# Holding back the first loads of layer one: a chunk is fetched once the chunk two ahead of it has landed

## The chip, the cores and the metric

The kernel runs on one core of a Trainium2 chip. The metric is device time in microseconds (us) of one execution; the runs give a median of 1670.48 us. The engines are named as in the profile: PE is TensorE with its weight loads PEld, DVE is VectorE, ACT is ScalarE, POOL is GpSimd, and SP is SyncE, which here only issues DMAs. An entry with a q behind the engine (SPq, ACTq) is that engine's instruction queue.

## The reference, cut to what matters

The reference is a two-layer streaming encoder on 256 tokens of width 2048 in float32. Each layer normalizes its input, multiplies it with one wide weight matrix, feeds four token mixers, gates and sums their outputs, and projects back:

```python
h = rmsnorm(x, pre_g)                                  # x: (1, 256, 2048)
pr = split_columns(jnp.einsum('bsd,de->bse', h, w_in)) # the input projection
ya = gmlp_branch(...) * silu(a_z);  yb = mla_branch(...) * silu(b_z)
yc = dsa_branch(...)  * silu(c_z);  yd = swa_sink_branch(...) * silu(d_z)
merged = sum(sigmoid(gate_b) * (y_b @ w_branch[b]) for b in range(4))
return x + rmsnorm(merged @ w_out, post_g)
```

Only the first columns of the input projection of the first layer matter here: 256 tokens by 2048 by 502 columns.

## The kernel before, in words

Weights stream through the core in chunks. A chunk of the mixer columns of w_in is two blocks of 128 rows by 502 columns, 502 KB of float32, and eight chunks (CPG = 8) make a group, that is one block of 502 output columns over the whole depth of 2048. There are four slots (SLOTS = 4) each for the tiles raw, w_hi and w_lo, and chunk j uses slot j modulo 4.

A chunk passes through five steps. SP issues the load into raw (`load`, L373), which adds 16 to the semaphore `raw_loaded[slot]` when it has landed. ACT copies raw to w_hi in the reduced format fp32r (`split`, L580). DVE subtracts and leaves the rest in w_lo (`split`, L918). PE runs twelve matmuls on the chunk (`chunk`, L1516 to L1518): two blocks of rows, two halves of the tokens, and three products each, so that the sum has more digits than one fp32r product. The last matmul counts `mm_done`, and ACT may then overwrite that slot of w_hi.

A slot of raw is free once DVE has made w_lo from it. So `load` waits with `lo_seen` for the w_lo of the chunk four ahead, from the fifth chunk on. This holds for the whole kernel.

The first group of layer one is special, since the input has to come in as well. The transposed x arrives in eight pieces of 256 KB, one for each chunk. Piece 0 comes from ACT's queue (L636, L637), and the pieces 1 to 7 from SP (`load_xT`, L381), each just ahead of its chunk. For each chunk ACT multiplies the piece by the norm's gain into lhs (L668) before it makes w_hi, and DVE makes the low part of lhs (L1076) before it makes w_lo. Chunk 0 is loaded in two halves (`load_first`, L386): the first half counts `first_loaded`, the second counts `raw_loaded[0]`.

SP works in program order, and a wait holds everything behind it. In the first group its order is: chunk 0 in halves, then for c from 1 to 7 piece c of x and chunk c. Before piece 2 it waits for the first half of chunk 0, and before piece 3 for the second half. From chunk 4 on, the weight load (not the piece of x ahead of it) waits for a free slot. Behind the first group come the chunks of the second group, with the four 512 KB blocks of x in token order (L406) put between them. ACT sums their squares (L653), and DVE makes the norm's factor rn from those; the drains of the group's result wait for it.

The lines that matter in the first group:

```python
if c > 0:
    if c == 2:
        sp.wait_ge(first_loaded, 16)
    if c == 3:
        sp.wait_ge(raw_loaded[0], 16)
    load_xT(c)
...
load(l, j0 + c + g * CPG, of(w_in, l, KC * c, KC, g0 * MW + g * MW, MW))
```

Of the kernel before, what the change touches and what calls it, by code (L numbers as in the profile page):

```python
# [52 lines left out]
SLOTS = 4  # L53
# [60 lines left out]
def trunk(nc, x, x_t, w_in, a_ln_g, a_w_t, b_q_norm_g, b_kv_norm_g, b_w_uq, b_w_ukv,  # L114
          c_ik_norm_g, d_sinks, w_branch, w_out, post_norm_g, tables, masks, out):
    with ExitStack() as ctx:
# [3 lines left out]
        def sem(name):  # L120
            return ctx.enter_context(nc.semaphore(name))
# [42 lines left out]
        raw_loaded = [sem(f"raw_loaded{s}") for s in range(SLOTS)]  # L164
# [19 lines left out]
        first_x, first_loaded, first_hi, warm = sem("first_x"), sem("first_loaded"), sem("first_hi"), sem("warm")  # L184
# [96 lines left out]
        def load_residual(eng, src, n):  # L281

            c = slice(n * NW, (n + 1) * NW)
            eng.dma_start(area[:, :, c], src[0].rearrange("(t p) d -> p t d", p=P)[:, :, c]).then_inc(res_loaded[n], 16)
# [23 lines left out]
        def _(sp):  # L308
# [56 lines left out]
            def load(l, j, src):  # L365

                slot = slot_of(l, j)
                if j >= SLOTS:
                    lo_seen(sp, l, j - SLOTS)
                elif l > 0:  # L370
                    lo_seen(sp, l - 1, CHUNKS + j - SLOTS)
                moves(l, j)
                sp.dma_start(wslot(raw, slot, src.shape[1:]), src).then_inc(raw_loaded[slot], 16)  # L373

            def of(w, l, k0, nk, c0, n):
                return w[bass.ds(l, 1), k0 * P:(k0 + nk) * P, bass.ds(c0, n)].rearrange("a (k p) n -> p (a k) n", p=P)

            def load_xT(c):

                a, b = KC * c * SEQ, KC * (c + 1) * SEQ  # L380
                sp.dma_start(proj[:, 0, 1024 + a:1024 + b], x_t[:, COLUMNS + a:COLUMNS + b]).then_inc(xt_loaded[c], 16)  # L381

            def load_first(k):

                n = w_shape(0)[1]
                sp.dma_start(wslot(raw, 0, (KC, n))[:, k:k + 1], of(w_in, 0, k, 1, 0, n)).then_inc(  # L386
                    first_loaded if k == 0 else raw_loaded[0], 16)

            for l in range(DEPTH):
                def mix_groups(g0, n, j0):  # L390
                    for g in range(n):
                        for c in range(CPG):
                            if l == 0 and g0 == 0 and g == 0:
                                if c > 0:
                                    if c == 2:
                                        sp.wait_ge(first_loaded, 16)
                                    if c == 3:
                                        sp.wait_ge(raw_loaded[0], 16)
                                    load_xT(c)
                                else:  # L400
                                    load_first(0)
                                    load_first(1)
                                    continue
                            if l == 0 and g0 == 0 and g == 1 and 1 <= c < 5:
                                w = slice((c - 1) * NW, c * NW)
                                sp.dma_start(wide[:, :, w], x[0].rearrange("(t p) d -> p t d", p=P)[:, :, w]).then_inc(x_loaded[c - 1], 16)  # L406
                            load(l, j0 + c + g * CPG, of(w_in, l, KC * c, KC, g0 * MW + g * MW, MW))
                mix_groups(0, LATENT_AT, 0)
                j = LATENT0
                nope, rope = B_HEADS * B_NOPE, B_HEADS * B_ROPE  # L410
                for src in (of(b_w_uq, l, 0, KC, 0, nope), of(b_w_uq, l, KC, KC, 0, nope), of(b_w_uq, l, 0, BKT, nope, rope),
                            of(b_w_ukv, l, 0, KC, 0, nope), of(b_w_ukv, l, 0, KC, nope, B_HEADS * B_V)):
                    load(l, j, src)
                    j += 1
                mix_groups(LATENT_AT, MG - LATENT_AT, LATENT0 + LATENT)
                for g2 in range(GATES // 2):
                    for h in range(2):
                        for c in range(CG):
                            j = GATE0 + h * CG + c + g2 * (2 * CG)
                            if c < CPG:  # L420
                                src = of(w_in, l, KC * c, KC, g2 * (2 * NW) + (MIX + h * NW), NW)
                            else:
                                k0 = KC * (c - CPG)
                                src = w_branch[bass.ds(l, 1), bass.ds(g2 // 2, 1), k0 * P:(k0 + KC) * P,
                                               bass.ds((g2 % 2) * (2 * NW) + h * NW, NW)].rearrange(
                                    "a b (k p) n -> p (a b k) n", p=P)
                            n, rest = divmod(j - (GATE0 + 12 * CG + 5), 5)
                            if rest == 0 and 0 <= n < NG:
                                sp.wait_ge(dve_s.sem, dve_s.at(l, "yD"))
                                if l > 0:  # L430
                                    sp.wait_ge(x_stored, l * (NG * 16))
                                load_residual(sp, out if l > 0 else x, n)
                            load(l, j, src)

                for g in range(NG):
                    for c in range(CPG):
                        load(l, OUT0 + c + g * CPG, of(w_out, l, KC * c, KC, g * NW, NW))

            for t in range(TT):
                for n in range(NG):  # L440
                    c = slice(n * NW, (n + 1) * NW)
# [1475 lines left out]
```

## Time and profile before

| what | value |
|---|---|
| median of three runs | 1670.48 us (1669.16 to 1671.70) |
| span of the profiled execution | 1667.8 us |
| time of its own beside the span | not given; the runs lie 1.4 to 3.9 us above the span |
| PE busy | 1654.4 us (99%) |
| granted TensorE clock, mean | 0.998 |
| DMA moved | 341.45 MB, mean 205 GB/s |

The span runs from the first to the last instruction of the profiled execution. PE is busy nearly all of it, so the places to look at are the short stretches where PE has to wait. The change touches only the first 20 us or so, and the rows below are from there, with one stretch of the later stream (60 to 100 us) for comparison.

### The profile page before, as it was taken

How to read it: one execution, taken by the hardware profiler on the slowest of the kernel's cores; microseconds unless marked ns; L12 is line 12 of the kernel's file. 1: busy time of each engine (PE TensorE's matmuls, PEld its weight loads, DVE VectorE, ACT ScalarE, POOL GpSimd, SP SyncE). 2: the span in 40 equal slices, each digit the busy share in tenths (PEclk: the TensorE clock that was granted, in tenths of full speed). 3: DMA queues.
4: the chain of work that ended last, by engine and by line, in shares of the span. 5: the costliest groups of instructions: out<-in, count | busy, mean ns of one | idle time of the engine just before them, and what ended most of it. 6: DMA issues, size and time to landing. Idle time of an engine off the chain costs nothing.

```text
span 1667.8 us, 20157 instructions
## 1 busy us (share of the span) xinstructions
PE 1654.4 (99%) x7678; PEld 1375.2 (82%) x7678; DVE 1055.8 (63%) x1336; ACT 770.1 (46%) x980; POOL 184.1 (11%) x223
## 2 busy tenths in 40 slices
PE   9999999999999999999999999999999999999997
PEld 7888888888888888888878888888888888888886
DVE  6458657777566555565574595677775665555655
ACT  7454444444444444444454534444444454444442
POOL 1000118520000000000010001194200000000000
PEclk9999999999999999999999999999999999999999
DMA  9765875876967867876576658768669677768663
GB/s 339 216 188 172 217 212 157 209 199 185 234 173 205 223 213 227 223 207 201 175 245 193 192 172 209 217 163 215 173 198 237 177 213 213 210 217 238 193 209 132
DMA packets 313889, 341.45 MB, mean 205 GB/s; under 512 B 156672, under 2 KB 207104, under 8 KB 313536
## 3 DMA queue, kind: packets, MB, share of 16 engines
q1 hardware_dynamic: 311776, 333.38, 69.8%
q0 software_dynamic: 1728, 6.50, 1.4%
q8 instruction: 60, 0.98, 0.2%
q14 instruction: 37, 0.30, 0.1%
q10 hardware_dynamic: 288, 0.28, 0.1%
HBM read 318.07 MB, written 4.19 MB: 193 GB/s over the span
## 4 chain that ended last, share of the span: by engine, by line
PE 98%; DVE 1%; DMA 1%; ACT 0%; issue 0%; SPq 0%; ACTq 0%; DVEq 0%
PE ps L1516 31%; PE ps L1518 31%; PE ps L1517 31%; PE ps L1560 1%; PE ps L1583 1%; DMA raw<-in_w_in_dram 1%; PE ps L1532 1%; PE ps L1759 0%; PE ps L1596 0%; PE ps L1695 0%; PE ps L1694 0%; PE ps L1693 0%; PE ps L1859 0%; PE ps L1857 0%; PE ps L1858 0%; DVE wide L1048 0%
## 5 line engine op out<-in xcount | busy, mean ns | idle before, releaser
L918 DVE TENSOR_TENSOR w_lo<-raw,w_hi 128x1024 fp32r<-128x1024 f32 (+1 forms) x575 | 715.6, 1254 | 545.4 <-ACT w_hi L580 544.0
L580 ACT ACTIVATE w_hi<-raw 128x1024 fp32r<-128x1024 f32 (+1 forms) x585 | 614.9, 1056 | 789.8 <-PE ps L1518 670.6
L1516 PE MATMUL ps<-w_hi,lhs 128*128 128x512 f32 (+1 forms) x2004 | 780.5, 389 | 1.4 <-DVE w_lo L918 1.1
L1517 PE MATMUL ps<-w_lo,lhs 128*128 128x512 f32 (+1 forms) x2004 | 777.1, 388 | 0.0
L1518 PE MATMUL ps<-w_hi,lhs 128*128 128x512 f32 (+1 forms) x2004 | 777.0, 388 | 0.0
L1516 PEld LDWEIGHTS ps<-w_hi,lhs 128*128 128x128 f32 x2004 | 376.1, 188 | 80.7 <-issue 4.6
L1518 PEld LDWEIGHTS ps<-w_hi,lhs 128*128 128x128 f32 x2004 | 376.1, 188 | 75.9
L1517 PEld LDWEIGHTS ps<-w_lo,lhs 128*128 128x128 f32 x2004 | 376.2, 188 | 74.6
L1516 PE MATMUL ps<-w_hi,yT 128*128 128x512 f32 (+1 forms) x280 | 107.2, 383 | 0.0
L1517 PE MATMUL ps<-w_lo,yT 128*128 128x512 f32 (+1 forms) x280 | 107.2, 383 | 0.0
L1518 PE MATMUL ps<-w_hi,yT 128*128 128x512 f32 (+1 forms) x280 | 107.2, 383 | 0.0
L466 POOL TENSOR_TENSOR tmp<-proj,tabs 128x512 f32<-128x512 f32 (+2 forms) x28 | 28.5, 1019 | 344.5 <-DVE proj L1207 271.8
L1518 PEld LDWEIGHTS ps<-w_hi,yT 128*128 128x128 f32 x280 | 52.6, 188 | 10.3
L1517 PEld LDWEIGHTS ps<-w_lo,yT 128*128 128x128 f32 x280 | 52.6, 188 | 10.3
L1516 PEld LDWEIGHTS ps<-w_hi,yT 128*128 128x128 f32 x280 | 52.6, 188 | 10.2
L568 POOL DMA_DIRECT2D proj<-in_post_norm_g_dram x2 | 1.2, 576 | 423.2 <-DVE yT L1412 423.2
L564 POOL TENSOR_TENSOR w_lo<-raw,w_hi 128x1024 fp32r<-128x1024 f32 x10 | 26.0, 2600 | 117.6 <-ACT w_hi L580 117.6
L785 ACT ACTIVATE gate<-ps,rn_half 128x512 f32<-128x512 f32 x60 | 37.5, 677 | 0.0
L1339 DVE SCALAR_TENSOR_TENSOR gate<-gate,ps 128x512 f32<-128x512 f32 x48 | 30.7, 681 | 1.8 <-PE ps L1518 1.8
L619 ACT ACTIVATE area<-ps,nmx 128x128 f32<-128x128 f32 (+2 forms) x64 | 25.2, 418 | 11.9 <-DVE nmx L1281 11.9
L490 POOL DMA_DIRECT2D out_dram<-wide x4 | 2.9, 725 | 248.2 <-DVE wide L1048 248.2
L1343 DVE TENSOR_TENSOR wide<-wide,gate 128x1024 f32<-128x1024 f32 x24 | 29.4, 1225 | 0.8
(193 smaller groups left out, 827.8 us busy)
## 6 DMA issues: line engine op xcount, KB each, us to landing
raw<-in_w_in_dram SPq DMA_DIRECT2D x256, 512.0 KB, 4.8
raw<-in_w_in_dram SPq DMA_DIRECT2D x191, 502.0 KB, 4.5
raw<-in_w_branch_dram SPq DMA_DIRECT2D x64, 512.0 KB, 4.5
raw<-in_w_out_dram SPq DMA_DIRECT2D x64, 512.0 KB, 4.6
raw<-in_b_w_uq_dram SPq DMA_DIRECT2D x6, 512.0 KB, 5.3
proj<-proj SPq DMA_DIRECT2D x96, 32.0 KB, 3.4
wide<-in_x_dram SPq DMA_DIRECT2D x4, 512.0 KB, 7.1
raw<-in_b_w_ukv_dram SPq DMA_DIRECT2D x4, 512.0 KB, 4.9
```

The lines of the kernel that those rows point to most:

```text
L466: pool.tensor_tensor(a, src, c4, ALU.mult)
L564: pool.tensor_tensor(wslot(w_lo, s, n), wslot(raw, s, n), wslot(w_hi, s, n).bitcast(F32), ALU.subtract).then_inc(pool_lo, 1)
L580: act.activation(wslot(w_hi, s, n), wslot(raw, s, n), ACT.Copy).then_inc(hi_done, 1)
L619: last = act.activation(prob[:, at + h * width + first:at + (h + 1) * width], bank(b, a + first, width - first), ACT.Exp, bias=nmx[:, t, h ...
L785: last = act.activation(gate[:, t], bank(t), ACT.Tanh, scale=rn_half[:, t:t + 1])
L918: dve.tensor_tensor(wslot(w_lo, s, n), wslot(raw, s, n), wslot(w_hi, s, n).bitcast(F32), ALU.subtract).then_inc(lo_done, 1)
L1339: last = dve.scalar_tensor_tensor(out=dst, in0=gate[:, t], scalar=1.0, in1=bank(2 + t), op0=ALU.add, op1=ALU.mult)
L1343: last = dve.tensor_tensor(cols, cols, gate[:], ALU.add)
L1516: pe.matmul(o, hi, wh[:, k], start=a, stop=False)
L1517: pe.matmul(o, hi, wl[:, k], start=False, stop=False)
L1518: mm = pe.matmul(o, lo, wh[:, k], start=False, stop=z)
L1532: return pe.transpose(ps[0:n, b, col:col + P], src, ident)
```

## The change

The two waits of the first group are replaced by one rule. Before piece c of x, for c from 2 to 7, SP waits until the weight chunk c-2 has landed:

```diff
                                 if c > 0:
-                                    if c == 2:
-                                        sp.wait_ge(first_loaded, 16)
-                                    if c == 3:
-                                        sp.wait_ge(raw_loaded[0], 16)
+                                    if c >= 2:
+                                        sp.wait_ge(raw_loaded[(c - 2) % SLOTS], ((c - 2) // SLOTS + 1) * 16)
                                     load_xT(c)
```

For c = 2 that is the second half of chunk 0 (instead of the first), for c = 3 it is chunk 1 (instead of chunk 0), and for c = 4 to 7 it is chunk 2 to 5 (instead of no wait). The weight load behind each piece keeps its wait for a free slot. No load, no copy and no matmul is added or taken away.

## Rows read from the trace of the kernel before

**Rows 1.** The page: busy time (share) xinstructions; chain that ended last, by engine.

```profile
PE 1654.4 (99%) x7678; PEld 1375.2 (82%) x7678; DVE 1055.8 (63%) x1336; ACT 770.1 (46%) x980; POOL 184.1 (11%) x223
...
PE 98%; DVE 1%; DMA 1%; ACT 0%; issue 0%; SPq 0%; ACTq 0%; DVEq 0%
```

**Rows 2.** The page, costliest groups: busy, mean ns | idle before it, releaser.

```profile
L1516 PE MATMUL ps<-w_hi,lhs 128*128 128x512 f32 (+1 forms) x2004 | 780.5, 389 | 1.4 <-DVE w_lo L918 1.1
```

**Rows 3.** Timeline, SP's queue: start us, duration us, engine, line, operation, tiles.

```profile
2.12 0.43 SPq L373 DMA_DIRECT2D raw<-in_w_in_dram  x1
4.40 0.33 SPq L381 DMA_DIRECT2D proj<-in_x_t_dram  x1
4.78 0.44 SPq L373 DMA_DIRECT2D raw<-in_w_in_dram  x1
5.36 0.37 SPq L381 DMA_DIRECT2D proj<-in_x_t_dram  x1
5.76 0.45 SPq L373 DMA_DIRECT2D raw<-in_w_in_dram  x1
6.26 0.47 SPq L381 DMA_DIRECT2D proj<-in_x_t_dram  x1
7.46 0.38 SPq L373 DMA_DIRECT2D raw<-in_w_in_dram  x1
```

**Rows 4.** DMA issues of chunks 1, 2, 3, 4: size, us from issue to landing.

```profile
raw<-in_w_in_dram SPq DMA_DIRECT2D x1, 502.0 KB, 5.3
...
raw<-in_w_in_dram SPq DMA_DIRECT2D x1, 502.0 KB, 6.1
...
raw<-in_w_in_dram SPq DMA_DIRECT2D x1, 502.0 KB, 7.1
...
raw<-in_w_in_dram SPq DMA_DIRECT2D x1, 502.0 KB, 7.4
```

**Rows 5.** Timeline, PE: first matmul of chunks 1, 2, 3, 6 and 9.

```profile
9.87 0.47 PE L1516 MATMUL ps<-w_hi,lhs 128*128 128x502 f32 x1 [0.62 <-DVE w_lo L918]
...
13.32 0.47 PE L1516 MATMUL ps<-w_hi,lhs 128*128 128x502 f32 x1 [0.52 <-DVE w_lo L918]
...
16.08 0.39 PE L1516 MATMUL ps<-w_hi,lhs 128*128 128x502 f32 x1
...
24.12 0.39 PE L1516 MATMUL ps<-w_hi,lhs 128*128 128x502 f32 x1
...
32.16 0.39 PE L1516 MATMUL ps<-w_hi,lhs 128*128 128x502 f32 x1
```

**Rows 6.** Timeline, ACT: w_hi of chunks 1, 2, 4 and 7, [idle before, releaser].

```profile
7.44 1.05 ACT L580 ACTIVATE w_hi<-raw 128x1004 fp32r<-128x1004 f32 x1 [0.43 <-DMA raw<-in_w_in_dram]
...
10.90 1.04 ACT L580 ACTIVATE w_hi<-raw 128x1004 fp32r<-128x1004 f32 x1 [1.62 <-DMA raw<-in_w_in_dram]
...
14.89 1.04 ACT L580 ACTIVATE w_hi<-raw 128x1004 fp32r<-128x1004 f32 x1 [0.19 <-DMA raw<-in_w_in_dram]
...
20.95 1.05 ACT L580 ACTIVATE w_hi<-raw 128x1004 fp32r<-128x1004 f32 x1 [0.16 <-DMA raw<-in_w_in_dram]
```

**Rows 7.** Timeline, DVE: w_lo of chunk 2, of chunk 9, of chunks 14 and 15.

```profile
11.97 1.20 DVE L918 TENSOR_TENSOR w_lo<-raw,w_hi 128x1004 fp32r<-128x1004 f32 x1 [1.46 <-ACT w_hi L580]
...
25.98 1.21 DVE L918 TENSOR_TENSOR w_lo<-raw,w_hi 128x1004 fp32r<-128x1004 f32 x1 [1.40 <-ACT w_hi L580]
...
40.53 2.32 DVE L918 TENSOR_TENSOR w_lo<-raw,w_hi 128x1004 fp32r<-128x1004 f32 x2
```

**Rows 8.** Stages: from:to, length, busy of each engine, clock, DMA share, GB/s.

```profile
0.00:10.88 10.88, 8.60 (x27) 4.60 (x28) 5.85 (x13) 5.59 (x10) 0.34 (x6) 1.00 0.84 275
10.88:20.96 10.08, 9.56 (x43) 7.78 (x42) 8.87 (x13) 9.22 (x16) 0.00 (x0) 1.00 1.04 384
60.00:100.00 40.00, 40.00 (x181) 33.60 (x180) 19.39 (x17) 16.60 (x18) 0.00 (x0) 1.00 0.67 193
```

**Rows 9.** DMA issues between 60 and 100 us: count, size, median us to landing.

```profile
raw<-in_w_in_dram SPq DMA_DIRECT2D x15, 502.0 KB, 4.5
```

## The prediction

> **What bounds the kernel now.** I read the page's busy shares first and the chain that ended last second: PE is busy for 1654.4 us of the span of 1667.8 us, and 98% of the chain is PE [rows 1]. So the kernel is a stream of matmuls, and a change to loads can only act where PE stands still for want of a chunk. The costliest groups say how often that is: the first matmul of a chunk (L1516) had 1.4 us of idle time ahead of it in all its 2004 instances, 1.1 us of that for w_lo [rows 2]. PE's timeline shows where: 0.62 us ahead of chunk 1 and 0.52 us ahead of chunk 2, both in the first group of layer one [rows 5]. From chunk 2 on, PE keeps its own pace: chunk 3 starts at 16.08, chunk 6 at 24.12 and chunk 9 at 32.16, which is 2.68 us a chunk [rows 5].
>
> Behind those two gaps stands the DMA. ACT waited 0.43 us for chunk 1 and 1.62 us for chunk 2 [rows 6]. The landing times follow from issue plus time to landing [rows 3, 4]: chunk 1 at 2.12 + 5.3 = 7.42, chunk 2 at 4.78 + 6.1 = 10.88, chunk 3 at 5.76 + 7.1 = 12.86, chunk 4 at 7.46 + 7.4 = 14.86. Chunk 7 is taken up at 20.95, right as it lands [rows 6], so the last three came 2.03 us apart. The stages show the DMA engines full from 10.88 to 20.96, at 384 GB/s [rows 8]: a chunk with its piece of x is 758 KB, 0.776 MB, and 0.776/384 GB/s is 2.02 us. So in this stretch the DMA runs faster than PE eats (2.03 against 2.68 us a chunk), and what the first two chunks lack is latency, not rate.
>
> **The change, part by part.**
>
> *The waits as instructions.* Two go, six come, all on SP. SP's piece of x at 5.36 follows the wait that it stands behind without a visible price beyond some 0.05 us [rows 3]; four more are 0.2 us of SP, which is not on the chain. Cost 0, at most 0.2 us.
>
> *Piece 2 and chunk 2.* They move from behind the first half of chunk 0 to behind the second half: piece 2 from 4.40 to 5.36, chunk 2 from 4.78 to 5.76 (what piece 3 and chunk 3 do today [rows 3]). They are 0.98 us later in the queue. But until 7.42 the engines are still on chunk 1, so the two stand in line either way. Cost between 0 (the line hides it) and +0.98 us (no line, chunk 2 is on the path to PE directly: landed 10.88, w_hi 10.90 to 11.94, w_lo 11.97 to 13.17, PE 13.32 [rows 5 to 7]). I take 0: the landing of chunk 1 at 7.42 lies 2 us behind the new issue.
>
> *Piece 3 and chunk 3.* They wait for chunk 1 (7.42): 5.36 becomes about 7.45, and 5.76 about 7.85. Chunk 2 is still in line until 10.88, so these find a queue with work too. Chunk 3 has 16.08 - 2.4 = 13.7 as its latest landing (2.4 us is what lay between chunk 2's landing and PE), and landed at 12.86: 0.8 us to spare.
>
> *Chunks 4 to 7.* New waits on chunks 2 to 5. Piece 4 goes from 6.26 to 10.93, chunk 4 from 7.46 to 11.35, and the rest accordingly. At most two chunks with their pieces are now in flight. Call pair time the time from the moment the wait clears to the landing of the weight chunk. The landing of chunk c is then that of chunk c-2 plus one pair time, while PE takes 5.36 us for two chunks. So the pair time decides, and 5.4 us is the point from which it costs anything. No row shows it in this state. Lower bound: 4.0 us, two chunks at the queue's pace of 2.03 us, if one of 16 engines is always the late one and never runs dry. Upper bound: 7.5 us, the pair of chunk 3 today (5.36 to 12.86 [rows 3, 4]), which includes standing in a long line. The nearest row is the later stream, where under two loads are in flight and the DMA is at 193 GB/s [rows 8]: a 502 KB load lands 4.5 us after issue [rows 9]. With 0.4 us for the piece's issue ahead of it and 0.68 us for its 256 KB at 384 GB/s that makes 5.6 us.
>
> With 5.6 us for chunks 4 to 7 and today's landings for 2 and 3: chunk 4 lands at 10.88 + 5.6 = 16.48, ready at 18.88, where PE comes free at 18.76: +0.12 us. Chunk 5 lands at 18.46, ready at 20.86, PE at 21.56: hidden. Chunk 6 lands at 22.08, ready at 24.48, PE at 24.24: +0.24. Chunk 7 lands at 24.06, ready at 26.46, PE at 27.16: hidden. The sum is +0.36 us. The same arithmetic gives 0 at 5.4 us or less, +1.2 us at 6.0, +2.2 us at 6.5, and +6.1 us at 7.5 (there chunk 2 is late as well).
>
> *What is queued behind.* SP's second group with the four blocks of x comes later by what chunk 7 loses, 24.06 against 20.96, 3.1 us. Chunk 9's w_lo is done at 27.19, and PE starts on it at 32.16 [rows 5, 7]: 5.0 us of cover. The x blocks lead to the norm's factor, behind which ACT and DVE make chunk 14; its w_lo is done at about 40.53 + 2.32/2 = 41.7 [rows 7], and PE would want it at 32.16 + 5 x 2.68 = 45.6, so 3.9 us of cover. Both hold; beyond a pair time of about 6 us the second begins to give way.
>
> The Trainium skill, "DMA: Bandwidth & Descriptors", section "Rules for kernel authors", advises to issue a DMA early and wait on it late so that its fixed setup overlaps; this change does the reverse for chunks 4 to 7, and by that advice the slower rival below, 1672.7, would be the result. The section "Queues, rings and completion order" of the same page says that on each DMA engine descriptors are consumed in ring order; by that rule a load issued later takes nothing away from an earlier one, so the gain named below would be nil and the time that of the forecast. The trace agrees so far: chunks 1 to 4 land in the order of issue [rows 3, 4].
>
> **Sum.** +0.36 us on a span of 1667.8 gives 1668.2; the runs' median lies 2.7 us above the span, so I carry the difference to the median: 1670.48 + 0.36 = 1670.8.
>
> **The rivals.**
>
> *Gain: the early chunks land sooner.* By 10.88 the DMA had moved 10.88 x 275 = 2.99 MB [rows 8], while all that was issued up to chunk 2 is three chunks of 502 KB, three pieces of 256 KB and 20 KB of gain columns, 2294 KB or 2.35 MB. So 0.64 MB of later loads (piece 3 and most of chunk 3) had gone ahead of the last bytes of chunk 2. If that was sharing, holding them back gives chunk 2 its bytes up to 0.64/384 GB/s = 1.7 us sooner, and PE's gap of 0.52 us goes; chunk 1 can gain at most ACT's 0.43 us. Together -0.95 us: 1669.5. Against it: landings in order of issue look like a queue whose 16 engines run unevenly, some already on chunk 3 while one lags on chunk 2. Then holding back idles the early ones and speeds up nobody. And the held-back loads now reach the queue at 8.5 or so, which is when today's engines get to them.
>
> *Slower: two in flight are too few.* The pair time comes out at 6.0 to 7.0 us, since two pairs at once load the DMA more than the later stream does (a pair each 2.8 us is 277 GB/s against 193). Then PE waits at chunks 4 and 6, and the price at 6.5 us is +2.2: 1672.7. It decides from 5.4 us on, and from about 7 us the loss is over 0.2%. For it speaks that every load of the first chunks takes 5.3 to 7.4 us [rows 4]; against it that these stood in line, which the waits remove.
>
> *The change does nothing.* The new waits would have to be met when SP comes to them. They are not: piece 4 was issued at 6.26, chunk 2 landed at 10.88 [rows 3, 4]. What may be is that all of it is hidden to the last 0.1 us; that is the forecast's own lower end, 1670.5.
>
> **How the numbers follow.** The forecast (0 to +0.9 us, 1670.5 to 1671.4) gets 0.60, the slower rival 0.24, the gain 0.16. The runs of the kernel before scatter by -1.3 to +1.2 us around their median, which is more than the forecast's own effect. The range goes from the gain with part of that scatter, 1668.7, to the slower rival with the same, 1673.5; outside it I leave pair times near 7 us and odd scatter, 2 in 10 at most. A measurement of this kernel can tell about 0.2%, 3.3 us, from no change. Faster by more than that would need three times the idle time that PE has here: 0.02, for scatter. Slower by more needs a pair time of 7 us or a failing cover at chunk 14: 0.07. That leaves 0.91 for within 0.2%.
>
> **What would show it right or wrong.** Right: SP's piece 4 at about 10.9 us and not at 6.3; DMA share below 1 in the stretch from 10 to 20 us; chunk 4 landing at 15 to 17 us; PE's idle time ahead of L1516 still 1 to 2 us in total, with the gap ahead of chunk 2 of about 0.5 us still there and small new ones at most ahead of chunks 4 and 6. The gain would show as chunk 2 landing at 9 to 10 us. The slower rival would show as gaps of 0.5 us and more ahead of chunks 4 and 6, with DMA waits in front of ACT's w_hi. I would be wrong in kind if a gap appeared where none of this reaches, behind 50 us, or if chunk 2 itself landed a microsecond later because it had been first in line for want of rivals.

## The result

The changed kernel takes 1673.37 us (median of 21 runs, 1671.63 to 1675.63); the kernel before takes 1670.78 us (21 runs, 1668.96 to 1673.12). The ratio is 1.0015, 95% interval 1.0009 to 1.0021: 2.6 us slower. The span of the profiled execution grows from 1667.8 to 1670.9 us, by 3.1 us. In every run on record the time lies 1.7 to 1.9 us above the run's own span; the 1.4 to 3.9 us in the table of the kernel before compares several runs with the span of one execution.

First the page of the changed kernel, busy times and the group of first matmuls (its line is L1514 now, since the diff took two lines away):

```profile
PE 1656.3 (99%) x7678; PEld 1376.6 (82%) x7678; DVE 1057.5 (63%) x1336; ACT 770.6 (46%) x980; POOL 183.7 (11%) x223
...
L1514 PE MATMUL ps<-w_hi,lhs 128*128 128x512 f32 (+1 forms) x2004 | 780.6, 390 | 2.6 <-DVE w_lo L916 2.3
```

PE's idle time for w_lo has gone from 1.1 us [rows 2] to 2.3 us, but it is in other places. The timeline of SP's queue shows that the waits bind as the diff says (start us, duration, line): piece 4 is now issued at 10.52, not 6.26 [rows 3].

```profile
5.33 0.33 SPq L381 DMA_DIRECT2D proj<-in_x_t_dram  x1
5.71 0.44 SPq L373 DMA_DIRECT2D raw<-in_w_in_dram  x1
7.40 0.33 SPq L381 DMA_DIRECT2D proj<-in_x_t_dram  x1
7.77 0.43 SPq L373 DMA_DIRECT2D raw<-in_w_in_dram  x1
10.52 0.33 SPq L381 DMA_DIRECT2D proj<-in_x_t_dram  x1
10.89 0.43 SPq L373 DMA_DIRECT2D raw<-in_w_in_dram  x1
```

In this profile the first group itself loses almost nothing. ACT takes up chunk 2 at 10.52 (10.90 before), chunk 4 at 15.05 (14.89) and chunk 7 at 22.07 (20.95) [rows 6], and PE starts chunk 6 at 24.30 (24.12) [rows 5]:

```profile
10.52 1.05 ACT L578 ACTIVATE w_hi<-raw 128x1004 fp32r<-128x1004 f32 x1 [0.43 <-DMA raw<-in_w_in_dram]
...
15.05 1.05 ACT L578 ACTIVATE w_hi<-raw 128x1004 fp32r<-128x1004 f32 x1 [0.40 <-DMA raw<-in_w_in_dram]
...
22.07 1.05 ACT L578 ACTIVATE w_hi<-raw 128x1004 fp32r<-128x1004 f32 x1 [0.31 <-DMA raw<-in_w_in_dram]
```

The loss stands 20 us later. PE's timeline shows the first matmul of chunk 6, and that of chunk 13 with a gap ahead of it:

```profile
24.30 0.39 PE L1514 MATMUL ps<-w_hi,lhs 128*128 128x502 f32 x1
...
44.19 0.49 PE L1514 MATMUL ps<-w_hi,lhs 128*128 128x502 f32 x1 [0.96 <-DVE w_lo L916]
```

Before, chunk 13 started four chunks after chunk 9, at 32.16 + 4 x 2.68 = 42.88 [rows 5], as its own row says: 1.3 us lost here.

```profile
42.88 0.39 PE L1516 MATMUL ps<-w_hi,lhs 128*128 128x502 f32 x1
```

The chain of waits of this stretch in the changed kernel says what led there (start us, duration, what):

```profile
26.17 11.69 DMA raw<-in_w_in_dram
37.88 1.05 ACT w_hi L578
38.95 1.20 DVE w_lo L916
40.37 0.25 DVE ms L1081
...
42.21 0.36 DVE nt L939 x2
43.02 1.12 DVE w_lo L916
44.19 0.49 PE ps L1514
```

It begins with the load of chunk 12, issued at 26.17, which took 11.7 us to land. Its w_lo, then the norm's factor (the small DVE steps), then the w_lo of chunk 13 follow on DVE in that order, and PE waits for the last. In the kernel before the same three points were earlier (ACT's w_hi of chunk 12, DVE's w_lo of chunks 12 and 13):

```profile
33.44 1.04 ACT L580 ACTIVATE w_hi<-raw 128x1004 fp32r<-128x1004 f32 x1 [0.44 <-DMA raw<-in_w_in_dram]
...
34.52 1.21 DVE L918 TENSOR_TENSOR w_lo<-raw,w_hi 128x1004 fp32r<-128x1004 f32 x1 [1.50 <-ACT w_hi L580]
...
38.75 1.20 DVE L918 TENSOR_TENSOR w_lo<-raw,w_hi 128x1004 fp32r<-128x1004 f32 x1
```

Chunk 12 is taken up 4.4 us later than before, chunk 13's w_lo is done 4.2 us later (44.13 against 39.95), and 42.88 - 39.95 = 2.9 us of that was covered. The stages say where the DMA time went: length, busy of each engine, clock, DMA share, GB/s, first of the changed kernel, then the third stretch of the kernel before.

```profile
0.00:10.88 10.88, 9.19 (x22) 5.20 (x23) 5.81 (x13) 6.07 (x11) 0.34 (x6) 1.00 0.82 267
10.88:20.96 10.08, 10.08 (x47) 8.46 (x46) 8.20 (x13) 8.29 (x14) 0.00 (x0) 1.00 0.95 317
20.96:30.00 9.04, 9.04 (x42) 7.61 (x41) 5.61 (x6) 5.16 (x9) 0.00 (x0) 1.00 1.02 343
```

```profile
20.96:30.00 9.04, 9.04 (x42) 7.58 (x42) 5.70 (x7) 6.46 (x12) 0.05 (x1) 1.00 1.02 368
```

By 30 us the changed kernel has moved 10.88 x 267 + 10.08 x 317 + 9.04 x 343 = 9.20 MB, the kernel before 10.19 MB [rows 8]. The missing 0.99 MB is 2.6 us of a DMA that runs at 384 GB/s. Most of it, 0.68 MB, is lost in the second stretch, where the DMA share falls from 1.04 [rows 8] to 0.95. Another 0.23 MB is lost in the third, where the share is 1.02 in both kernels and only the rate is lower; why is not shown. From 30 to 35 us both DMAs are full, with the second group, the blocks of x and POOL's tables, so nothing is made good there:

```profile
30.00:35.00 5.00, 5.00 (x24) 4.20 (x23) 1.31 (x2) 3.46 (x7) 1.24 (x2) 1.00 1.04 383
```

```profile
30.00:35.00 5.00, 5.00 (x24) 4.21 (x23) 1.88 (x3) 4.00 (x10) 1.20 (x2) 1.00 1.05 386
```

Only from 35 to 45 us does the changed kernel move more than the kernel before, by 0.5 MB. I call this the debt.

Nearly all the rest of the 3.1 us is one gap of 1.36 us at 1217.86, in layer two, where nothing of the change reaches. The timelines of POOL, DVE and PE there, first of the changed kernel, then of the kernel before (which had no gap):

```profile
1214.33 2.39 POOL L562 TENSOR_TENSOR w_lo<-raw,w_hi 128x1024 fp32r<-128x1024 f32 x1 [7.79 <-ACT w_hi L578]
1214.47 3.33 DVE L916 TENSOR_TENSOR w_lo<-raw,w_hi 128x1024 fp32r<-128x1024 f32 x1
1217.86 0.50 PE L1514 MATMUL ps<-w_hi,lhs 128*128 128x512 f32 x1 [1.36 <-DVE w_lo L916]
```

```profile
1213.12 3.43 POOL L564 TENSOR_TENSOR w_lo<-raw,w_hi 128x1024 fp32r<-128x1024 f32 x1 [8.00 <-ACT w_hi L580]
1213.07 1.22 DVE L918 TENSOR_TENSOR w_lo<-raw,w_hi 128x1024 fp32r<-128x1024 f32 x1
```

DVE's subtraction takes 1.22 us when it starts just ahead of POOL's, and 3.33 us when it starts just behind it. The two starts lie 0.14 us apart in the first pair and 0.05 us in the second. The same pair comes once in each layer, at about 385 and 1215 us. I call it the lottery. Without knowing it, the profile's 3.1 us would be read as one effect.

### The profile page after: what moved, and what is told of

It is laid out like the page before. It is cut to its first block, busy times and chain, and to the rows that moved or that the text cites. A ratio compares the mean times of both kernels' runs of the same rounds, so it can differ in the third digit from the quotient of the medians.

```text
span 1670.9 us, 20157 instructions
## 1 busy us (share of the span) xinstructions
PE 1656.3 (99%) x7678; PEld 1376.6 (82%) x7678; DVE 1057.5 (63%) x1336; ACT 770.6 (46%) x980; POOL 183.7 (11%) x223
## 4 chain that ended last, share of the span: by engine, by line
PE 95%; DVE 2%; DMA 2%; issue 1%; ACT 0%; SPq 0%; DVEq 0%; ACTq 0%
PE ps L1514 30%; PE ps L1516 30%; PE ps L1515 30%; DMA raw<-in_w_in_dram 2%; PE ps L1558 1%; PE ps L1581 1%; DVE w_lo L916 1%; PE ps L1530 1%; DVE proj L1308 0%; PE ps L1757 0%; PE ps L1594 0%; PE ps L1693 0%; PE ps L1692 0%; PE ps L1691 0%; PE ps L1857 0%
## 5 line engine op out<-in xcount | busy, mean ns | idle before, releaser
L1514 PE MATMUL ps<-w_hi,lhs 128*128 128x512 f32 (+1 forms) x2004 | 780.6, 390 | 2.6 <-DVE w_lo L916 2.3
L1514 PEld LDWEIGHTS ps<-w_hi,lhs 128*128 128x128 f32 x2004 | 376.2, 188 | 82.0 <-DVE w_lo L916 3.7
L1514 PE MATMUL ps<-w_hi,yT 128*128 128x512 f32 (+1 forms) x280 | 107.2, 383 | 0.0
L1514 PEld LDWEIGHTS ps<-w_hi,yT 128*128 128x128 f32 x280 | 52.6, 188 | 10.2
L1515 PEld LDWEIGHTS ps<-w_lo,yT 128*128 128x128 f32 x280 | 52.6, 188 | 10.2
L465 POOL TENSOR_TENSOR tmp<-proj,tabs 128x256 f32<-128x256 f32 (+2 forms) x28 | 30.1, 1076 | 0.0
```

The costliest lines, as they stand in the source:

```text
L465: pool.tensor_tensor(b[:, :, 0], src[:, :, 1], s3, ALU.mult)
L1514: pe.matmul(o, hi, wh[:, k], start=a, stop=False)
L1515: pe.matmul(o, hi, wl[:, k], start=False, stop=False)
```

## The experiments

Three theories. **Debt**: as above, the waits on chunks 4 to 7 starve the DMA, and the price is paid at chunk 13. **Early**: the loss arises in the first group, where chunks come late, as the prediction had it. **Chance**: the change costs nothing, and the difference is scatter, the lottery above all.

**Only one part of the change, and other depths.** In this cut, <chunk c-2 landed> stands for the wait on that chunk as the change writes it.

```diff
# e1_first_two                       # e2_from_four: the old waits, and
+if c in (2, 3):                     +if c >= 4:
+    sp.wait_ge(<chunk c-2 landed>)  +    sp.wait_ge(<chunk c-2 landed>)
# e3_three_ahead: c == 2 as before   # e4_one_ahead
+if c >= 3:                          +if c >= 2:
+    sp.wait_ge(<chunk c-3 landed>)  +    sp.wait_ge(<chunk c-1 landed>)
```

> Only chunks 2 and 3 are held back (until chunk 0 and chunk 1 have landed); chunks 4 to 7 go as in the kernel before. Debt theory (DMA time lost while chunks 4 to 7 are held back stays in the queue, reaches the blocks of x and the norm's factor, and stops PE at chunk 13): the DMA stays full from 11 to 21 us at some 380 GB/s, chunk 13 starts without a gap, chunk 2 lands near 10.5, and the time is that of the kernel before, -0.5 to +0.2 us. Early theory (the loss arises in the first group, where chunks come late): if chunks 2 and 3 are the late ones, half of the loss or more is here, +1 us or more. Chance theory (scatter: the slow first matmuls, the stall in layer two): +1 to +3 us, as with the full change.

> The old waits ahead of chunks 2 and 3, and the new ones for chunks 4 to 7. Debt theory: the whole loss is here, +2 to +3 us against the kernel before, with the DMA at 310 to 330 GB/s from 11 to 21 us, chunk 12 landing at 37 to 38 us and a gap of 1 us or more ahead of chunk 13. Early theory: gaps of 0.3 us and more ahead of chunks 4 and 6. Chance theory: not told from the full change.

> From chunk 3 on a load waits for the chunk three ahead instead of two (chunk 2 as before). Debt theory: with three in flight the DMA is nearly full, 360 GB/s or more from 11 to 21 us; the debt stays under the 2.9 us of cover at chunk 13, no gap there, and the time is within 0.7 us of the kernel before. Early theory: also no loss, and no change of the rate is needed for it. Chance theory: +1 to +3 us.

> From chunk 2 on a load waits for the chunk right ahead of it, so that one chunk and its piece of x are in flight. Each then takes its whole time alone, some 4.3 to 4.8 us, against 2.68 us that PE takes for a chunk. Early theory and debt theory both: gaps of 1.5 to 2 us ahead of each of chunks 3 to 7, some +10 us in the first group. Debt theory: PE's delay there covers the debt of about the same size, chunk 13's gap is under 3 us, and the sum is +10 to +14 us. Chance theory: no forecast.

Measured against 1671.00 us of the kernel before in the same group of runs: e1 1671.67 (1.0005, interval 0.9996 to 1.0014), e2 1672.27 (1.0008, 0.9999 to 1.0016), e3 1670.75 (1.0000, 0.9987 to 1.0013), e4 1682.51 (1.0066, 1.0054 to 1.0079). Only e4 is clear of the scatter, +11.5 us, inside its forecast. By the medians e1's +0.7 us is more than debt theory allowed it, and e2's +1.3 us less than it asked for. One run of e3 took 1680.47 us, and two later ones of the kernel before 1677.48 and 1679.05; no profile shows such a run, and the cause is open. The profiles tell more. The stage from 10.88 to 20.96 of e1, e2, e3 and e4:

```profile
10.88:20.96 10.08, 10.08 (x46) 8.23 (x45) 9.35 (x14) 8.97 (x16) 0.00 (x0) 1.00 1.03 375
```

```profile
10.88:20.96 10.08, 10.08 (x47) 8.47 (x46) 7.91 (x12) 7.25 (x13) 0.00 (x0) 1.00 0.94 321
```

```profile
10.88:20.96 10.08, 10.08 (x46) 8.46 (x46) 9.91 (x15) 9.12 (x15) 0.00 (x0) 1.00 1.05 381
```

```profile
10.88:20.96 10.08, 7.63 (x32) 5.50 (x31) 5.49 (x9) 4.95 (x7) 0.00 (x0) 1.00 0.51 163
```

The waits on chunks 4 to 7 alone (e2) starve the DMA as the whole change does (321 and 317 GB/s); without them (e1) or three deep (e3) it stays full. And of these only e2 has the gap at chunk 13, with no gap ahead of chunks 4 and 6:

```profile
43.45 0.50 PE L1518 MATMUL ps<-w_hi,lhs 128*128 128x502 f32 x1 [0.95 <-DVE w_lo L920]
```

That speaks for debt against early. The run times could not say it: e1's profile showed the lottery lost in both layers (here the first),

```profile
386.52 0.50 PE L1514 MATMUL ps<-w_hi,lhs 128*128 128x512 f32 x1 [1.39 <-DVE w_lo L916]
```

and the 27 runs of the kernel before fall into three heaps, 1669.0 to 1669.4, 1670.8 to 1671.1 and 1672.3 to 1673.2, some 1.7 us apart: none, one or two draws lost.

**The same without the lottery.** In all the kernels that follow, the chunk at stake is no longer POOL's; DVE makes its w_lo right behind the one it collided with:

```diff
-POOL_LO = [..., GATE0 + 3 * CG, GATE0 + 3 * CG + 2, GATE0 + 3 * CG + 5]
+POOL_LO = [..., GATE0 + 3 * CG, GATE0 + 3 * CG + 2]
...
                     if G == 3:
+                        splits(l, j + 5, j + 6)
                         select("sel1", 1, 4, 6)
...
-                        splits(l, j + 5, j + 8)
+                        splits(l, j + (6 if G == 3 else 5), j + 8)
```

> The kernel before, but in gate group 3 of each layer the sixth chunk's w_lo is made by DVE, ahead of a piece of its selection, instead of by POOL. Lottery theory (two places at 386 and 1215 us where DVE and POOL both want to make a w_lo at the same moment; when POOL is first, DVE's takes 3.3 to 3.4 us instead of 1.2 and PE loses 1.6 us): the steps of 1.6 us between the runs vanish, all runs lie within 0.7 us of each other, near the fastest runs of the kernel before, 1669.2. If it is wrong, the runs still scatter over 1669 to 1673.

> The changed kernel with the same edit in gate group 3. Debt theory: 1.2 to 1.6 us slower than the kernel before with that edit, all of it at chunk 13, whose gap is the only large one of the first 50 us. Chance theory (the change itself costs nothing, and the 2.6 us are the lottery and the slow first matmuls): within 0.3 us of it. If the change costs its full 2.6 us without the lottery, both are wrong.

> Only chunks 2 and 3 held back, with the edit in gate group 3. Debt theory: no debt, no gap at chunk 13, and chunk 2 a little earlier: 0.3 to 0.8 us faster than the kernel before with that edit, near 1668.5. Early theory: slower than it.

> The changed kernel with the edit in gate group 3, and the four blocks of x of the second group half as large (256 KB each; the norm's factor is made from half of the columns, so this part of the computation is left out). Debt theory: 1 MB less to move is 2.7 us at 384 GB/s, the debt fits under the cover at chunk 13, the gap there goes, and it is as fast as the kernel before with the edit or up to 0.7 us faster. Early and chance theory: no faster than the changed kernel with the edit.

| kernel, all with this edit | median us | lowest to highest of 11 runs |
|---|---|---|
| n_before | 1669.16 | 1668.88 to 1670.38 |
| n_after | 1671.59 | 1670.26 to 1672.70 |
| n_first_two | 1670.11 | 1669.03 to 1670.64 |
| n_after_half_x | 1669.96 | 1669.16 to 1670.41 |

The heaps are gone: ten of the eleven runs of n_before lie in 1668.88 to 1669.44. So the lottery is shown as the source of the steps. And the change costs 2.4 us without it: chance has fallen. The runs of n_after still scatter over 2.4 us, which the lottery does not explain. Debt's forecast was too small (1.2 to 1.6), so debt at chunk 13 as I had stated it was not the whole of it, and n_first_two went against it: holding back chunks 2 and 3 alone costs 0.95 us, where I expected a gain. n_after's profile has a gap of 1.43 us ahead of chunk 2 and one of 0.96 us ahead of chunk 13:

```profile
14.10 0.47 PE L1515 MATMUL ps<-w_hi,lhs 128*128 128x502 f32 x1 [1.43 <-DVE w_lo L916]
...
45.37 0.49 PE L1515 MATMUL ps<-w_hi,lhs 128*128 128x502 f32 x1 [0.96 <-DVE w_lo L916]
```

Halving the blocks of x takes away 1.6 of the 2.4 us, and the gap at chunk 13 is no longer in that profile, where chunk 12 is taken up at 34.56 us instead of 39.12. It leaves 0.8 us over n_before, where debt theory expected none, and a gap of 1.08 us ahead of chunk 2. What was open: whether the two parts stand by themselves, and whether halving x gains something of its own.

**Each part alone, the other sharer, and the control.** n_from_four and n_three_ahead are e2 and e3 with the edit above; the third moves POOL's tables; the two with half blocks leave out half of the sum of squares:

```diff
# n_after_late_consts
-pool.wait_ge(mm_done, SLOTS + CPG)
+pool.wait_ge(mm_done, SLOTS + 2 * CPG)
# n_before_half_x, and n_after_half_x
-w = slice((c - 1) * NW, c * NW)
+w = slice((c - 1) * NW, (c - 1) * NW + NW // 2)
...
-last = squares(i, slice(i * NW, (i + 1) * NW))
+last = squares(i, slice(i * NW, i * NW + NW // 2))
```

> With the edit in gate group 3: the old waits ahead of chunks 2 and 3, the new ones for chunks 4 to 7 only. The loss of 2.4 us (1671.59 against 1669.16) has so far one part that halving the blocks of x removes (1.6 us) and one that holding back chunks 2 and 3 alone brings (0.9 us). Debt theory, two parts: this kernel shows the first part alone, +1.2 to +1.8 us, 1670.4 to 1671.0, with the gap ahead of chunk 13. If holding back 4 to 7 costs all of it whatever happens to chunks 2 and 3: 1671.3 to 1671.9. If the part of chunks 2 and 3 was scatter of the run, also the latter.

> With the edit in gate group 3: chunk 2 as in the kernel before, from chunk 3 on a load waits for the chunk three ahead. Without the lottery's edit chunk 2 landed at 9.76 here, 1.1 us earlier than in the kernel before, and the DMA stayed full (381 GB/s from 11 to 21 us). If that is the rule and not one run's luck: PE's gap ahead of chunk 2 goes, no debt, 0.3 to 0.8 us faster than 1669.16, 1668.4 to 1668.9. If it was luck: 1669.0 to 1669.4.

> The changed kernel with the edit in gate group 3, and POOL's loads of masks, tables, position weights and gains (some 1.2 MB, issued at 29 us) held back by one group of chunks, to 51 us. They share the DMA engines with the late chunks and blocks of x. Debt theory: chunk 12 lands at 35 to 36.5 us instead of 37.9 to 39.1, the gap ahead of chunk 13 shrinks by 1 us or more, and the time is 1669.8 to 1670.6 against 1671.59. If the debt is only a matter of SP's own queue: no change, 1671.3 to 1671.9.

> Control: the kernel before with the edit in gate group 3 and the four blocks of x half as large (the norm's factor from half of the columns; this part of the computation is left out). There is no gap ahead of chunk 13 to remove, so debt theory expects 1669.0 to 1669.4, the same as with whole blocks (1669.16). If halving the blocks gains 0.5 us or more here too, the 1.6 us that it gained in the changed kernel are not the debt.

| kernel, all with the edit | median us | lowest to highest of 11 runs |
|---|---|---|
| n_from_four | 1670.79 | 1670.04 to 1671.33 |
| n_three_ahead | 1669.33 | 1669.02 to 1669.89 |
| n_after_late_consts | 1670.35 | 1669.91 to 1670.97 |
| n_before_half_x | 1669.11 | 1668.94 to 1669.51 |

These four and the four above come from two groups of runs, in which the kernel before had medians of 1669.96 and 1669.49 us. The control stands: half blocks gain nothing where there is no debt (1669.11 against 1669.16), so the 1.6 us that they gained in the changed kernel are debt. The waits on chunks 4 to 7 alone cost 1670.79 - 1669.11 = 1.7 us, as expected. Those on chunks 2 and 3 cost 0.95 us; together 2.6 us, and n_after measured 2.4. POOL's tables out of the way give 1.2 us back, and the gap at chunk 13 shrinks; but chunk 12 is taken up at 37.27 us, not at 35 to 36.5 as expected, and the kernel before was not run with the tables moved. The first matmul of chunk 13 in n_from_four, then in n_after_late_consts:

```profile
43.72 0.49 PE L1519 MATMUL ps<-w_hi,lhs 128*128 128x502 f32 x1 [0.95 <-DVE w_lo L920]
```

```profile
43.52 0.49 PE L1515 MATMUL ps<-w_hi,lhs 128*128 128x502 f32 x1 [0.26 <-DVE w_lo L916]
```

The sum of 2.6 us should not be read as two prices that add up. In seven of the eight profiles of kernels with this edit the span less the start of chunk 13 is 1625.0 to 1625.1 us, in n_before's it is 1625.4 us: what the variants gain or lose is settled by when PE starts chunk 13. And in all six profiles with a gap there, e4's among them, PE starts it 6.25 to 6.31 us after ACT takes up chunk 12, whatever PE did before; so the gap at chunk 2 in n_after is not added to the one at chunk 13. The waits on chunks 2 and 3 act there through the debt: n_after had moved 8.8 MB by 30 us, n_from_four 9.7 MB, and chunk 12 is taken up at 39.12 against 37.47 us. Where there is no gap at chunk 13, as in n_first_two and n_after_half_x, the late start of chunk 2 is carried on to it.

n_three_ahead is no faster than n_before (+0.2 us on the control). The early chunk 2 of e3's profile was not luck of one run, though: in the four profiles with the old waits for chunks 2 and 3 and later loads held back (e2, e3, n_from_four, n_three_ahead) ACT takes up chunk 2 at 9.8 to 10.2 us, in the three with all the old waits (the kernel before, n_before, n_before_half_x) at 10.2 to 11.2. But it takes up chunk 1 at 7.6 to 8.1 us instead of 7.3 to 7.6, and PE, which starts chunk 1 later, gains no time by it. Why chunk 1 comes later is open.

n_before and n_three_ahead are the versions that came out below both kernels: ratios to the kernel before 0.9993 (0.9984 to 1.0002) and 0.9991 (0.9980 to 1.0001). Both intervals touch 1, and by the medians of the same group of runs the gain is 0.3 and 0.6 us; so a gain is likely and not shown, and it would be that of the edit in gate group 3.

## Why the prediction was right, and where it was not

The time lies in the range, and the sign is the forecast's. The size is not: +0.36 us forecast, +2.6 measured, +2.4 without the lottery. That the time lies in the range is in part luck: the range was kept wide for the slower rival and the scatter, and the loss came by neither. By its steps:

- *What bounds the kernel* held. PE's 98% of the chain and its few gaps were the right place to look.
- *The waits bind*: piece 4 at 10.52, forecast 10.93. The rival that nothing happens is out.
- *The pair time* was taken as 5.6 us. In the changed kernel's profile it was 4.5 us for chunk 4 (10.52 to 14.99: issue 10.89 plus 4.1 to landing), 5.2 for chunk 5, 4.9 for chunk 6. All are under the 5.4 us from which PE would wait, and there is no gap ahead of chunks 4 and 6. So the term of +0.36 us is 0. (The sum was also wrong in itself: with PE already 0.12 us late at chunk 4, chunk 6 adds only another 0.12, so 5.6 us gives +0.24.) And the slower rival's mechanism is not what happened, though its +2.2 us is close to the result. The right size came out of the wrong place.
- *The step that failed* is "What is queued behind": "the x blocks lead to the norm's factor, behind which ACT and DVE make chunk 14 ... so 3.9 us of cover. Both hold". DVE's order has the w_lo of chunk 13, not 14, behind the norm, and its cover was 2.9 us, less than the 3.1 us of delay that I had forecast. (A failing cover there was named, as a way to lose over 0.2%.) And I sized the delay as the lateness of chunk 7 (3.1 us forecast, 1.1 us measured) and carried it on unchanged. It grew to 4.4 us at chunk 12: the second group, the blocks of x and POOL's tables all came into a DMA that was already full. Halving the blocks of x and moving the tables each took more than a microsecond of it away.
- *Piece 2 and chunk 2*, cost between 0 and +0.98 us, taken as 0: measured +0.95 us by times in n_first_two, which holds back chunk 3 as well, taken as hidden too. That this is close to the bound's other end need not be its mechanism: SP issues chunk 2 at 5.61 us there, 0.7 to 1.2 us later than in the profiles with all the old waits, and ACT takes it up at 11.35, 0.2 to 1.1 us later. How it comes about is not settled: chunk 2 landed between 9.8 and 11.2 us in the profiles with the old waits and between 10.1 and 11.7 with the new.
- *The gain* by freeing chunk 2 of later loads did not show in times: n_three_ahead, which takes only later loads away, is not faster. Chunk 2 did land earlier in the four profiles named above, which speaks for the sharing that this rival assumed, and chunk 1 later, which it did not foresee. In the changed kernel chunk 2 is taken up at 10.52 us, outside the 9 to 10 us that the rival asked for.
- *The sum* carried 2.7 us from the span to the median. Each run has 1.7 to 1.9 us beside its own span, so the rest, some 0.9 us, is scatter: the profiled execution had no gap at either place of the lottery, and the median run was slower than it.
- The Trainium skill, "DMA: Bandwidth & Descriptors", section "Rules for kernel authors", was cited for issuing early and waiting late. Its advice has the right sign here: going against it cost 2.4 us. But the runs show the cost as a DMA that was less full (317 against 384 GB/s) and not as gaps ahead of chunks 4 and 6, and none of them measures the setup by itself.

## What to carry to other kernels

Where a DMA is full for a long stretch, bytes that it does not move at the start of it are a debt; here it was paid where cover was thinnest in the whole stretch, 20 us later. So look for the work with the least slack until the DMA first has room again, not only for the next consumers. A limit on loads in flight has to be deep enough to keep the DMA full: here three chunks were (381 and 382 GB/s from 10.88 to 20.96 us), two were not (293 to 333 in six profiles). And before a difference of 2 us is explained, look at the runs of both kernels: if they come in heaps, find the race that makes them and take it out.

## What the runs showed of the hardware that I had not expected

Two subtractions of the same shape on DVE and POOL exclude each other: the one that starts first takes 1.22 us on DVE and 2.39 on POOL, as it does alone; the one that starts 0.05 to 0.14 us later takes 3.3 to 3.4 us. The Trainium skill, "SBUF — State Buffer", section "Who interferes with whom", says that a DVE instruction with two inputs in SBUF contends with a GpSimd instruction that reads SBUF, and that their shared pair of ports is an exclusive lock; these rows agree.

In the profiles of the changed kernel, of n_before and of n_after_late_consts most matmuls of chunk 0 ran 0.42 us apart, against 0.22 in the kernel before, while the row of that stretch gives a granted clock of 1.00. A matmul of chunk 0 of the changed kernel, then of the kernel before:

```profile
8.39 0.62 PE L1652 MATMUL ps<-w_hi,lhs 128*128 128x502 f32 x1
```

```profile
8.19 0.39 PE L1654 MATMUL ps<-w_hi,lhs 128*128 128x502 f32 x1
```

PE had been idle for 0.50 us ahead of chunk 0 in the one and 0.47 us in the other, and up to 1.1 us in profiles that ran it at full speed (e1). What decides it stays open. In the changed kernel it cost little: chunk 1 began 1.02 us later (10.89 against 9.87), but chunk 2, which in the kernel before had to wait for its load, only 0.25 us (13.57 against 13.32).
